# Attention outputs with queries on the partitions, scaled there and transposed afterwards

### Which function is being tuned?

```python
def sparse_attend(q, ks, vs, valid):
    b, nq = q.shape[:2]
    qg = q.reshape(b, nq, N_KV_HEADS, N_HEADS // N_KV_HEADS, HEAD_DIM)
    s = jnp.einsum('bqhgd,bqnhd->bqhgn', qg, ks).astype(jnp.float32) * HEAD_DIM ** -0.5
    s = jnp.where(valid[:, :, None, None, :], s, -jnp.inf)
    p = jax.nn.softmax(s, axis=-1).astype(vs.dtype)
    o = jnp.einsum('bqhgn,bqnhd->bqhgd', p, vs)
    return o.reshape(b, nq, ATTN_WIDTH)
```

### What does the change do?

The value products swap their operands: `ptT` of a block (128 queries wide) becomes the weights and the 64 value columns of the head are moved, so that the result has queries on partitions. VectorE scales a bank's eight heads by the reciprocals, one per query and head, into two new tiles `otok`; TensorE transposes them in four blocks into `bankC`; ScalarE copies those to `qT`. The spreading of the reciprocals over the partitions and the multiplication on head channels go. The turn is moved from the second unit of a group of eight to the third, and the signals that free the banks move with it.

```diff
-        def out_bank(t, c):
+        def out_tokens(t, pos):
             if t < NT - 1:
-                return SETS[c // 4][:, 2, c % 4 * P:(c % 4 + 1) * P]
-            return SETS[c][:, 2, P:2 * P]
+                return SETS[pos // 8][:, 2, pos % 8 * HD:(pos % 8 + 1) * HD]
+            return setA[:, 2, 2 * P + pos * HD:2 * P + (pos + 1) * HD]
...
# values(c)
-                o = out_bank(t, pos // 2)
-                for b in range(nb):
-                    kn = min(P, WID[t] - b * P)
-                    for h in range(2):
-                        kv = kv_of(u + h)
-                        mm = pe.matmul(o[h * HD:(h + 1) * HD, :], vtok[0:kn, b, kv * HD:(kv + 1) * HD],
-                                       ptT[0:kn, (u + h) % 4, b, :], start=b == 0, stop=b == nb - 1)
+                for h in range(2):
+                    kv = kv_of(u + h)
+                    for b in range(nb):
+                        kn = min(P, WID[t] - b * P)
+                        mm = pe.matmul(out_tokens(t, pos + h), ptT[0:kn, (u + h) % 4, b, :],
+                                       vtok[0:kn, b, kv * HD:(kv + 1) * HD], start=b == 0, stop=b == nb - 1)
                 mm.then_inc(o_done, 1)

-            def turn_recip(i, u, n):
-                pe.wait_ge(rl_ready, i + 1)
+            def turn_out(i, u, n):
+                pe.wait_ge(o_copied, i + 1)
                 pe.wait_ge(pt_evac[0], TURNED[0][u])
                 for k in range(n):
-                    for h in range(2):
-                        mm = pe.matmul(bankC[h * HD:(h + 1) * HD, k * P:(k + 1) * P],
-                                       rl[:, 2 * k + h:2 * k + h + 1].to_broadcast([P, HD]), ident[:, :],
-                                       start=True, stop=True)
+                    mm = pe.transpose(bankC[:, k * P:(k + 1) * P], otok[k // 2][:, k % 2 * P:(k % 2 + 1) * P], ident[:, :])
                 mm.then_inc(rt_turned, 1)
...
# TensorE, over the units
-                if u % 8 == 1 and u > 8:
-                    turn_recip(u // 8 - 1, u, 4)
+                if u % 8 == 2 and u > 8:
+                    turn_out(u // 8 - 1, u, 4)
                     scores_to(u)
                     transposes(u)
...
# ScalarE: copy_out(i), now at the third unit of a group
-                act.wait_ge(o_done, 4 * (i + 1))
+                act.wait_ge(rt_turned, i + 1)
                 act.activation(qT[:, 4 * j:4 * j + 4, t * P:(t + 1) * P],
-                               SETS[j][:, 2, :].rearrange("p (c q) -> p c q", q=P), ACT.Identity).then_inc(o_copied, 1)
+                               bankC[:, :].rearrange("p (c q) -> p c q", q=P), ACT.Identity).then_inc(ot_evac, 1)
...
# VectorE
-            def result(i):
-                t, j = i // 2, i % 2
-                o = qT[:, 4 * j:4 * j + 4, t * P:(t + 1) * P]
-                v.wait_ge(o_copied, i + 1)
-                v.wait_ge(rt_turned, i + 1)
-                v.tensor_tensor(o, bankC[:, :].rearrange("p (c q) -> p c q", q=P), o, ALU.mult).then_inc(ot_evac, 1)
+            def result(i, n, src):
+                v.wait_ge(rl_ready, i + 1)
+                v.wait_ge(o_done, min(4 * (i + 1), len(AU) // 2))
+                if i:
+                    v.wait_ge(rt_turned, i)
+                for half in range((n + 3) // 4):
+                    es_ = slice(4 * half, 4 * half + 4)
+                    ins = v.tensor_tensor(otok[half][:, :].rearrange("p (e d) -> p e d", d=HD),
+                                          src[:, 256 * half:256 * half + 256].rearrange("p (e d) -> p e d", d=HD),
+                                          rl[:, es_].unsqueeze(2).to_broadcast([P, 4, HD]), ALU.mult)
+                ins.then_inc(o_copied, 1)
...
             for u, (t, pos) in enumerate(AU):
-                if u % 8 == 1 and u > 8:
-                    result(u // 8 - 1)
...
                 masks_to(u)
                 if u % 8 == 0 and u:
                     recip(u // 8 - 1, 8)
+                if u % 8 == 1 and u > 8:
+                    result(u // 8 - 1, 8, SETS[(u // 8 - 1) % 2][:, 2, :])
```

More of the change, by code:

```diff
@@ L148, in build @@
         kis = r.take("kis", [NS, 68])
+        otok = [at("otok0", [P, 256], F32, r.cur)]
         ksam = r.take("ksam", [NS, 256])
@@ L230, in build @@
         stail = w.take("stail", [P, NKV, LAST])
+        otok.append(w.take("otok1", [P, 256]))
         NB = CONVD // P
@@ L1958, in tails @@
             def tails():
-                pe.wait_ge(ot_evac, 2 * (NT - 2) + 1)
+                pe.wait_ge(o_copied, 2 * (NT - 2) + 1)
                 for g in range(NKV):
@@ L1991, in transposes @@
                         pe.wait_ge(pt_evac[bank], dn[bank])
-                    if bank == 0 and u > 8:
-                        pe.wait_ge(ot_evac, (u - 1) // 8)
+                    if bank == 0 and u > 9:
+                        pe.wait_ge(ot_evac, (u - 2) // 8)
                     for b in range(nb):
@@ L2003, in values @@
                 wait_both(pe, pt_evac, u + 2)
-                j, first = (pos // 8, pos % 8 == 0) if t < NT - 1 else (pos // 2, True)
-                if first and t:
-                    pe.wait_ge(ot_evac, 2 * (t - 1) + j + 1)
+                if t and (pos % 8 == 0 if t < NT - 1 else pos == 0):
+                    pe.wait_ge(o_copied, 2 * (t - 1) + pos // 8 + 1)
                 if u == UL:
@@ L2066, in pe_attn @@
             values(len(AU) // 2 - 1)
-            turn_recip(2 * (NT - 1), len(AU), 2)
+            turn_out(2 * (NT - 1), len(AU), 2)
             pe.wait_ge(ot_evac, 2 * NT)
@@ L2163, in copy_out @@
                 t, j = i // 2, i % 2
-                act.wait_ge(o_done, 4 * (i + 1))
+                act.wait_ge(rt_turned, i + 1)
                 act.activation(qT[:, 4 * j:4 * j + 4, t * P:(t + 1) * P],
-                               SETS[j][:, 2, :].rearrange("p (c q) -> p c q", q=P), ACT.Identity).then_inc(o_copied, 1)
+                               bankC[:, :].rearrange("p (c q) -> p c q", q=P), ACT.Identity).then_inc(ot_evac, 1)
             def copy_last(j):
-                act.wait_ge(o_done, UL // 2 + j + 1)
+                act.wait_ge(rt_turned, 2 * (NT - 1) + 1)
                 act.activation(qT[:, 4 * j:4 * j + 4, FULL:L],
-                               out_bank(NT - 1, j).rearrange("p (g q) -> p g q", q=QP)[:, :, 0:LAST],
-                               ACT.Identity).then_inc(o_copied, 1)
+                               bankC[:, j * P:(j + 1) * P].rearrange("p (g q) -> p g q", q=QP)[:, :, 0:LAST],
+                               ACT.Identity).then_inc(ot_evac, 1)
             def exps(u):
@@ L2289, in recip @@
                 if i:
-                    v.wait_ge(rt_turned, i)
-                v.reciprocal(rl[:, 0:n], lsum[:, i // 2 % 2, i % 2 * 8:i % 2 * 8 + n]).then_inc(rl_ready, 1)
-            def result(i):
-                t, j = i // 2, i % 2
-                o = qT[:, 4 * j:4 * j + 4, t * P:(t + 1) * P]
-                v.wait_ge(o_copied, i + 1)
-                v.wait_ge(rt_turned, i + 1)
-                v.tensor_tensor(o, bankC[:, :].rearrange("p (c q) -> p c q", q=P), o, ALU.mult).then_inc(ot_evac, 1)
[L2301 to L2307, removed]
+                    v.wait_ge(o_copied, i)
+                v.reciprocal(rl[:, 0:n], lsum[:, i // 2 % 2, i % 2 * 8:i % 2 * 8 + n]).then_inc(rl_ready, 1)
+            def result(i, n, src):
+                v.wait_ge(rl_ready, i + 1)
+                v.wait_ge(o_done, min(4 * (i + 1), len(AU) // 2))
+                if i:
+                    v.wait_ge(rt_turned, i)
+                for half in range((n + 3) // 4):
[4 more added lines that the diff above has]
+                ins.then_inc(o_copied, 1)
             def tail_mask(step):
@@ L2370, in dve_attn @@
             recip(2 * (NT - 1), NKV)
-            for j in range(2):
-                last_result(j)
+            result(2 * (NT - 1), NKV, setA[:, 2, 2 * P:4 * P])
             v.wait_ge(ot_evac, 2 * NT)
```

### What does the profiler show before the change?

One profiled execution on the slowest core, in us unless ns is written; L12 is line 12 of the kernel. 1 busy time (PEld: TensorE's weight loads), 2 busy tenths in 40 slices (PEclk: granted clock), 3 DMA queues, 4 the chain that ended last, 5 costly groups with the idle time before them and its releaser, 6 DMA issues.

```text
span 3496.9 us, 61232 instructions
## 1 busy us (share of the span) xinstructions
PE 3324.8 (95%) x23650; PEld 3134.1 (90%) x23650; DVE 2239.4 (64%) x3252; ACT 1056.0 (30%) x2033; POOL 1505.0 (43%) x800
## 2 busy tenths in 40 slices
PE   7899999999899999999889888999999899999998
PEld 6899999998798899999767756889999899999998
DVE  7645445446577999998676656986382845445444
ACT  2322222222232211233576525761100322222221
POOL 3443433442233444444356615974444343443442
PEclk9999999999999999999899999999999999999999
DMA  2121111112212222232233238943251021111111
GB/s 87 37 61 36 48 60 36 52 57 74 52 43 74 80 93 95 79 97 92 62 104 91 72 107 204 233 118 126 81 189 44 25 61 37 48 60 36 48 60 61
DMA packets 392901, 272.76 MB, mean 78 GB/s; under 512 B 144974, under 2 KB 368542, under 8 KB 392748
## 3 DMA queue, kind: packets, MB, share of 16 engines
q1 hardware_dynamic: 372936, 225.76, 23.2%
q10 hardware_dynamic: 19812, 44.95, 3.4%
HBM read 211.05 MB, written 59.81 MB: 77 GB/s over the span
## 4 chain that ended last, share of the span: by engine, by line
PE 83%; DVE 8%; issue 3%; ACT 2%; POOL 2%; SPq 1%; DMA 1%; ACTq 0%; PEldq 0%; DVEq 0%; POOLq 0%; PEld 0%
PE set L384 19%; PE set L385 19%; PE set L386 19%; PE bankD L384 2%; PE bankC L384 2%; PE bankC L386 2%; PE bankC L385 2%; PE bankD L386 2%; PE bankD L385 2%; PE set L1982 1%; PE set L2015 1%; PE set L2638 1%; PE set L2648 1%; PE bankC L1995 1%; PE bankD L2617 1%
## 5 line engine op out<-in xcount | busy, mean ns | idle before, releaser
L384 PE MATMUL set<-hhi,whi 128*128 128x352 f32 (+2 forms) x3600 | 1142.1, 317 | 41.6 <-ACT sg L876 15.9
L385 PE MATMUL set<-hlo,whi 128*128 128x352 f32 (+2 forms) x3600 | 1127.3, 313 | 0.0
L386 PE MATMUL set<-hhi,wlo 128*128 128x352 f32 (+2 forms) x3600 | 1126.1, 313 | 0.0
L384 PEld LDWEIGHTS set<-hhi,whi 128*128 128x128 f32 x3600 | 682.3, 190 | 65.3 <-issue 39.8
L385 PEld LDWEIGHTS set<-hlo,whi 128*128 128x128 f32 x3600 | 681.8, 189 | 3.7 <-issue 0.2
L386 PEld LDWEIGHTS set<-hhi,wlo 128*128 128x128 f32 x3600 | 681.7, 189 | 0.0
L364 POOL TENSOR_TENSOR whi<-wraw,ones 128x1024 fp32r<-128x1024 f32 x106 | 266.6, 2515 | 772.1 <-PE set L386 729.7
L728 POOL TENSOR_TENSOR wlo<-wraw,whi 128x512 fp32r<-128x512 f32 x160 | 247.5, 1547 | 218.6 <-ACT whi L910 170.4
L367 POOL TENSOR_TENSOR wlo<-wraw,whi 128x1024 fp32r<-128x1024 f32 x106 | 278.7, 2629 | 8.3
L728 POOL TENSOR_TENSOR ring_lo<-wraw,ring_hi 128x512 fp32r<-128x512 f32 x120 | 171.7, 1439 | 232.8 <-ACT ring_hi L910 181.3
L1043 DVE TENSOR_TENSOR hidf<-set,hidf 128x524 f32<-128x524 f32 x120 | 84.2, 702 | 278.3 <-PE set L386 239.3
(11 more groups left out here) (453 smaller groups left out, 7449.7 us busy)
## 6 DMA issues: line engine op xcount, KB each, us to landing
wraw<-in_w_in SPq DMA_DIRECT2D x64, 512.0 KB, 3.8
wraw<-in_w_ffn_gate SPq DMA_DIRECT2D x44, 512.0 KB, 3.8
wraw<-in_w_ffn_up SPq DMA_DIRECT2D x44, 512.0 KB, 4.0
wraw<-in_w_ffn_down SPq DMA_DIRECT2D x44, 512.0 KB, 3.7
abc<-acsD SPq DMA_DIRECT2D x8, 1856.0 KB
xcD<-cv ACTq DMA_DIRECT2D x24, 520.0 KB, 2.7
zD<-spill ACTq DMA_DIRECT2D x16, 524.0 KB, 2.7
sraw<-sD SPq DMA_DIRECT2D x2, 4192.0 KB, 14.2
```

Source lines behind the costliest of these rows:

```text
L384: pe.matmul(out, w1, r1, start=start, stop=False, skip_group_check=resumed)
L385: pe.matmul(out, w1, r2, start=False, stop=False, skip_group_check=resumed)
L386: return pe.matmul(out, w2, r1, start=False, stop=stop, skip_group_check=resumed)
```

### What were the times without the change?

| what | before |
|---|---|
| time, median of three | 3500.02 us |
| time of the profiled execution | 3498.91 us |
| its span | 3496.9 us |
| TensorE matmul busy | 3324.8 us (95%) |
| TensorE weight load busy | 3134.1 us (90%) |
| VectorE busy | 2239.4 us (64%) |
| ScalarE busy | 1056.0 us (30%) |
| GpSimd busy | 1505.0 us (43%) |
| mean granted TensorE clock | 0.981 |

### What happened to the run time?

The kernel now needs 2.1% more time.

The changed kernel took 3573.88 us (median of four runs, 3565.99 to 3578.56), beside 3500.37 us for the kernel before: a ratio of 1.0209, with a 95% interval of 1.0186 to 1.0232, or 73.5 us more. The forecast was 3562 us, within 3535 to 3590.

A forecast was written before the change was run, and what follows sets the result against it. TensorE was taken to set the pace in the prompt attention. Value products +54, turning -7, reciprocal waits -6 and the turn's wait +25 made +66 us, less 4 hidden elsewhere: 3562 us, range 3535 to 3590.

The forecast's parts named there:

- The price of a value instruction: Prompt attention, TensorE: 110 ns instead of 59, priced from tail scores (16 columns moved) and float32 sums of squares (116 columns).
- 62 us of loads: Value products on TensorE: 1224 x 51 ns, +62 us; half of the first four query tiles' 16 us hides, +54 remain.
- The turn itself and the end of the wait for the reciprocals: Four transposes replace 16 turning instructions in each of 16 groups, -7 us; the waits for the reciprocal go, -6 us.
- The wait of the turn: TensorE waits for VectorE's mask and two scalings, some 2.2 us at wide tiles, 1 at narrow: +25 us over 16 groups.
- The total, 62 us more: Whole kernel: +66 us summed, less 4 for waits elsewhere hidden by the slower pace; chance of slower 0.94.
- The other side: Value products: 128-wide loads hide wholly, about 30 ns each, -35 us; kernel about 3477 us; chance of faster by over 0.2% 0.04.

### Why was the prediction right in its total and where its terms were off?

The change made the kernel 2.09% slower (3573.9 us against 3500.4), and the main cause is the load of TensorE's weights. With the operands of the value products (the attention probabilities times the values) swapped and nothing else changed, the kernel before became 41 us slower (3548.1 us). A value instruction used to load 64 columns of weights and move 128, and two heads' instructions ran side by side, about 110 ns for the two; now it loads 128 columns, moves 64 and takes 110 ns alone, and there are 1224 of them. The second cause is a wait that the change placed on TensorE, with the clock that fell after some of these waits: TensorE now turns the results of eight heads by four transposes (the turn), and waits for VectorE to scale them first. With the turn one head later and all else kept, 42 us came back (3535.6 us).

- **The price of a value instruction, forecast 110 ns from two other products with 128-wide loads.** Right: 32 of them take 3.52 us. That the load sets it, and not the move, was shown by moving 32 columns instead of 64, which left them at 109 ns. Of the two products that gave the price, only the one that moves 16 columns told load and move apart; 116 columns would take nearly as long to move (an estimate of 98 ns, from 216 ns for 256). The Trainium skill (TensorE: Matmul & The Clock Gate, LDWEIGHTS) says that a load takes its number of columns over 1.2 GHz, an estimate of 107 ns for 128 columns; by that rule the trace agrees, with 110 at the full clock. At the halved clock they were 207 to 209 ns apart, and there the measurement decides. The same page of the Trainium skill (Weight-path perf modes) keeps the fast weight load from float32, and no two of the 1224 value loads started less than 108 ns apart.
- **62 us of loads, of which 8 would hide in the first four query tiles and 4 elsewhere.** The first number was near (TensorE busy 60 us more with the operands swapped alone, of which 9 are an estimate of the slower clock: 1.2 GHz for 45 us instead of 27, and half of the difference lost), the second too small: 17 us went into time in which TensorE used to wait for other engines. So the term was 41 us with the turn of before, 43 with the new turn one head later, and not 50.
- **The turn itself and the end of the wait for the reciprocals, forecast 13 us saved.** Right, near enough: with the old operands and the turn one head later the kernel took 3493.0 us, 11 us less than before.
- **The wait of the turn, forecast 25 us.** The idle time was sized well: 28.1 us, in 17 turns, all but the last one the mask of a head and then two scalings of 0.42 us. Its price was not. This step left out the clock. Against the turn one head later the wait cost 22 us with the old operands (3515.0 us against 3493.0), but 41 with the wide loads. There the granted clock was at 1.2 GHz for 96 us of the stage instead of 55, and value products behind one such wait ran at 209 ns instead of 109; TensorE's idle time (49.7 us instead of 31.0) is the other half.
- **The total, 62 us more, measured 73.5.** The loads were forecast at 50 us and came to 43, the wait at 25 and came to 41, the saving at 13 and came to 11. The first two errors, 7 and 16 us, went opposite ways, so it is partly luck that the total is nearer than its terms.
- **The other side, 3477 us, with loads wholly hidden.** It didn't come. No load of 128 columns hid behind a move of 64, or of 32. Its gain of 35 us was also misread: it halved 59 ns, but that is one instruction's share of two that run side by side. By the estimate of 54 ns for a move of 64 columns (from 216 ns for 256), even a wholly hidden load would have gained about 6 us (1224 times 5 ns).

### What carries over to other kernels?

Before swapping operands, ask two things of a matmul: how long it takes to load its weights beside moving its columns, and whether two of them run side by side. Here 64-wide weights let two heads share TensorE, and 128-wide weights ended that, while the shorter move saved nothing because the load took 110 ns. The distance between starts of another product with the same weight width and few columns moved, even in another stage, gave the price before anything was built. A wait put on TensorE can cost its length and also what the clock does after it, so put work that is ready between the last product and the wait; here one head later gave back 42 us for 28 us of idle time.

### What did the runs show that had not been expected?

- The cost of the wait depended on what TensorE did around it. With the same idle time at the turn (28.3, 28.1 and 28.1 us), the attention ran at 1.2 GHz for 51 us with 64-wide loads and 128 columns moved, 96 us with 128-wide loads and 64 moved, and 156 us with 32 moved. Halving the data moved made the kernel 15 us slower, since no instruction became shorter and the clock was low for 60 us more. The Trainium skill (TensorE: Matmul & The Clock Gate, What's actually happening) puts it that the throttled clock is the default and that activity releases it; the turn after which the clock was at 0.50 agrees, but TensorE's idle time doesn't put the three runs in their order (61, 50 and 48 us over the attention, for 51, 96 and 156 us at 1.2 GHz). What about the shorter moves lowers the clock was not tested.
- Weight loads slow down with the clock as matmuls do: 109 ns at the full clock and 207 to 209 ns at half of it, for 64 and for 32 columns moved alike.
- The two halves of the change cost 41 us (operands swapped alone) and 11 us (operands put back) and 73 together. With the turn one head later the swapped operands cost 43 us again, in place of 62, so the missing 20 us belong to the wait and the wide loads together.
